# Value products by two matmuls instead of three, with the high and low operand side by side, in a hybrid attention block

**Profile.** One profiled execution on the slowest core, in us unless ns is written; L12 is line 12 of the kernel. 1 busy time (PEld: TensorE's weight loads), 2 busy tenths in 40 slices (PEclk: granted clock), 3 DMA queues, 4 the chain that ended last, 5 costly groups with the idle time before them and its releaser, 6 DMA issues.

```text
span 1909.0 us, 23987 instructions
## 1 busy us (share of the span) xinstructions
PE 1879.7 (98%) x8981; PEld 1617.2 (85%) x8981; DVE 1175.1 (62%) x1582; ACT 756.2 (40%) x1390; POOL 89.1 (5%) x150
## 2 busy tenths in 40 slices
PE   6999999999999999999999999999999999999999
PEld 5788999999998888888888787877888888888887
DVE  5635643554343588898424626468878787877675
ACT  5423532353234146312702413265545454544443
POOL 1101110111010010000100000000000000000000
PEclk9999999999999999999999999999999999999999
DMA  7321322143213111012102604222222222257543
GB/s 252 140 93 66 134 90 93 51 138 117 88 51 119 53 45 45 14 53 66 37 31 57 188 23 154 78 78 67 72 94 72 93 74 91 66 194 275 166 142 100
DMA packets 133974, 184.18 MB, mean 96 GB/s; under 512 B 15929, under 2 KB 63033, under 8 KB 133881
## 3 DMA queue, kind: packets, MB, share of 16 engines
q1 hardware_dynamic: 125817, 172.33, 27.7%
q10 hardware_dynamic: 8064, 10.59, 1.5%
HBM read 142.92 MB, written 39.96 MB: 96 GB/s over the span
## 4 chain that ended last, share of the span: by engine, by line
PE 92%; DVE 4%; DMA 1%; ACT 1%; SPq 1%; issue 1%; POOL 0%; ACTq 0%; DVEq 0%
PE psum L240 29%; PE psum L242 29%; PE psum L241 29%; PE psum L495 1%; PE psum L970 1%; DMA grp<-group_out 1%; DVE wlo L198 1%; DMA x_rows<-in_x 1%; DVE grp L1449 0%; PE psum L351 0%; DVE acc L889 0%; DVE acc_odd L889 0%; ACT grp L1467 0%; PE psum L1725 0%; PE psum L920 0%
## 5 line engine op out<-in xcount | busy, mean ns | idle before, releaser
L240 PE MATMUL psum<-whi,act_lo 128*128 128x512 f32 x768 | 314.9, 410 | 2.3 <-DVE act_lo L1508 0.9
L242 PE MATMUL psum<-whi,act_hi 128*128 128x512 f32 x768 | 304.5, 396 | 0.0
L241 PE MATMUL psum<-wlo,act_hi 128*128 128x512 f32 x768 | 304.4, 396 | 0.0
L240 PEld LDWEIGHTS psum<-whi,act_lo 128*128 128x128 f32 x768 | 194.9, 254 | 17.4 <-issue 2.1
L242 PEld LDWEIGHTS psum<-whi,act_hi 128*128 128x128 f32 x768 | 195.1, 254 | 15.4
L241 PEld LDWEIGHTS psum<-wlo,act_hi 128*128 128x128 f32 x768 | 196.0, 255 | 13.2
L240 PE MATMUL psum<-act_hi,wlo 128*128 128x512 f32 x512 | 202.2, 395 | 0.0
L242 PE MATMUL psum<-act_hi,whi 128*128 128x512 f32 x512 | 199.6, 390 | 0.0
L241 PE MATMUL psum<-act_lo,whi 128*128 128x512 f32 x512 | 199.3, 389 | 0.0
L193 ACT CAST whi<-stage 128x512 fp32r<-128x512 f32 x200 | 120.4, 622 | 173.8 <-PE psum L242 165.6
L198 DVE TENSOR_TENSOR wlo<-stage,whi 128x512 fp32r<-128x512 f32 x200 | 129.0, 685 | 94.7 <-ACT whi L193 93.9
(11 more groups left out here) (247 smaller groups left out, 3587.4 us busy)
## 6 DMA issues: line engine op xcount, KB each, us to landing
stage<-in_w_in SPq DMA_DIRECT2D x144, 256.0 KB, 4.0
u_raw<-in_w_up SPq DMA_DIRECT2D x44, 512.0 KB, 5.0
stage<-in_w_down SPq DMA_DIRECT2D x44, 256.0 KB, 4.2
w_sums<-stage SPq DMA_DIRECT2D x44, 256.0 KB, 2.5
gated_scratch<-g_buf SPq DMA_DIRECT2D x22, 512.0 KB, 2.6
gated<-gated_scratch SPq DMA_DIRECT2D x44, 256.0 KB, 3.6
d_raw<-w_sums SPq DMA_DIRECT2D x44, 256.0 KB, 2.6
d_raw<-in_w_down SPq DMA_DIRECT2D x33, 256.0 KB, 3.4
```

The costliest lines, as they stand in the source:

```text
L240: nc.tensor.matmul(dst, lhs[1], rhs[0], start=first, stop=False, skip_group_check=True)
L241: nc.tensor.matmul(dst, lhs[0], rhs[1], start=False, stop=False, skip_group_check=True)
L242: return nc.tensor.matmul(dst, lhs[0], rhs[0], start=False, stop=last, skip_group_check=True)
```

**Starting point.**

| what | before |
|---|---|
| median of 3 runs | 1910.48 us (1909.32 to 1911.99) |
| profiled execution, its own time | 1910.8 us |
| span of its profile | 1909.0 us |
| TensorE busy with matmuls | 1879.7 us (98%) |
| VectorE busy | 1175.1 us (62%) |
| ScalarE busy | 756.2 us (40%) |
| share of TensorE in the chain that ended last | 92% |
| granted TensorE clock | 0.998 |

**Computes.**

```python
# one head group; keys and values are the tile's own block of 128 and the block before it
scores = jnp.einsum("brnqhd,brnkhd->brnhqk", qb, kk).astype(jnp.float32) * (Dh ** -0.5) + bias
scores = jnp.where(mask[:, None], scores, -jnp.inf)
m = jnp.max(scores, axis=-1, keepdims=True)
p = jnp.exp(scores - m)
l = jnp.sum(p, axis=-1, keepdims=True)
o = jnp.einsum("brnhqk,brnkhd->brnqhd", p.astype(v.dtype), vv).astype(jnp.float32)
...
# memory cross-attention, 4 heads of 128
s = jnp.einsum("bshd,bmhd->bhsm", q, mk).astype(jnp.float32) * (HEAD_DIM ** -0.5)
p = jax.nn.softmax(s, axis=-1).astype(mv.dtype)
o = jnp.einsum("bhsm,bmhd->bshd", p, mv)
```

**Change tried.** High and low parts of keys, of values and of the cross-attention's probabilities are put side by side in one tensor. Where `three` made three matmuls of 128 columns, `two` makes one of 256 columns (high times high in one half of the result, high times low in the other) and one of 128 columns (low times high, added to the first half). The two halves are added when they leave PSUM: ScalarE copies the first half, VectorE adds the second. This is done for the value products of all Q tiles and of the first six X tiles, and for the scores of the narrow Q tiles, whose halves VectorE adds with the bias. A value result is now 1,024 columns wide and takes bank 7 and a second bank: bank 6 in the third group, elsewhere bank 2, which the head norm's transposes use too. The semaphore waits that this needs are added.

```diff
-        kT = [at("k_hi", off, [NH, S], F32R), at("k_lo", off + 16384, [NH, S], F32R)]
-        vT = [at("v_hi", off + 32768, [NT, CW], F32R), at("v_lo", off + 49152, [NT, CW], F32R)]
+        k_both = at("k_both", off, [2, NH, S], F32R)
+        v_both = at("v_both", off + 32768, [2, NT, CW], F32R)
+        kT, vT = ([a[:, part] for part in range(2)] for a in (k_both, v_both))
...
+        bact_raw = at("bact_raw", FREE + 16384, [FT, S])
...
-        x_pt = [at("x_pt_hi", FREE + 49152, [2 * NH * P], F32R), at("x_pt_lo", FREE + 53248, [2 * NH * P], F32R)]
+        x_pt_both = at("x_pt_both", FREE + 49152, [2, 2 * NH * P], F32R)
+        x_pt = [x_pt_both[:, part] for part in range(2)]
...
+                self.paired = kind == "Q" or kind == "X" and t < NT - 2
+                self.low_bank = 6 if kind == "Q" and g == NG - 1 else 2
+                self.narrow = kind == "Q" and self.width == P
...
+        def pair_bank(tl, h):
+
+            return psum[:, tl.low_bank if h < 2 else 7, h % 2 * 2 * P:(h % 2 + 1) * 2 * P].rearrange(
+                "p (z d) -> p z d", z=2)
+
+        def pair_parts(tl):
+
+            halves = (psum[:, b, :].rearrange("p (h z d) -> p h z d", h=2, z=2) for b in (tl.low_bank, 7))
+            return [(half[:, :, 0, :], half[:, :, 1, :]) for half in halves]
+
+        def two(pe, dst, one, both, other, first, last):
+
+            nc.tensor.matmul(dst, one, both, start=first, stop=False, skip_group_check=True)
+            return nc.tensor.matmul(dst[:, 0, :], other, both[:, 0, :], start=False, stop=last, skip_group_check=True)
...
+        def raw_tile(t):
+            return bact_raw[:, :, t * P:(t + 1) * P]
+
+        def pair_dst(tl):
+            return ob[:, tl.t % 2, :].rearrange("p (h d) -> p h d", h=NH) if tl.kind == "Q" else raw_tile(tl.t)
...
+                        if tiles[end - 1].kind == "X":
+                            pe.wait_ge(o_read, 2 * tiles[end - 3].a + 2)
...
+                    earlier = tile_of(part, i - 5, "QX")
+                    if earlier and earlier.paired:
+                        pe.wait_ge(o_read, 2 * earlier.a + 2)
...
-                        mm = three(pe, banks(3)[:, h * 256:h * 256 + tl.width], (tl.qT[0][:, h, :], tl.qT[1][:, h, :]),
-                                   (keys[0][:, h, :], keys[1][:, h, :]), True, True)
+                        dst = banks(3)[:, h * 2 * P:(h + 1) * 2 * P]
+                        if tl.narrow:
+                            mm = two(pe, dst.rearrange("p (z d) -> p z d", z=2), tl.qT[0][:, h, :],
+                                     k_both[:, :, h, c0:c0 + P], tl.qT[1][:, h, :], True, True)
+                        else:
+                            mm = three(pe, dst[:, 0:tl.width], (tl.qT[0][:, h, :], tl.qT[1][:, h, :]),
+                                       (keys[0][:, h, :], keys[1][:, h, :]), True, True)
...
-                    if tl.kind == "Q" or tl.t == 0:
-                        if tl.a >= 1:
-                            pe.wait_ge(o_read, tl.a)
-                    else:
+                    if tl.last and tl.kind == "X":
                         pe.wait_ge(b_lo, tl.t)
+                    elif tl.a >= 1:
+                        pe.wait_ge(o_read, 2 * tl.a)
+                    if tl.paired and tl.low_bank == 2:
+                        pe.wait_ge(hn_lo, max(other.n for other in tiles[:i] if other.kind != "V") + 1)
                     for h in range(NH):
                         for j in range(tl.width // P):
                             c = (h * tl.width // P + j) * P
                             probs = [half[:, c:c + P] for half in tl.pt]
+                            ends = j == 0, j == tl.width // P - 1
+                            if tl.paired:
+                                dst = pair_bank(tl, h)
+                                if tl.kind == "Q":
+                                    mm = two(pe, dst, probs[0], v_both[:, :, tl.t - tl.prev + j, h * HD:(h + 1) * HD],
+                                             probs[1], *ends)
+                                else:
+                                    vals = [half[:, j, h * HD:(h + 1) * HD] for half in mv]
+                                    mm = two(pe, dst, vals[0], x_pt_both[:, :, c:c + P], vals[1], *ends)
+                                continue
...
-                            mm = three(pe, psum[:, 7, h * HD:(h + 1) * HD], lhs, rhs, j == 0,
-                                       j == tl.width // P - 1)
+                            mm = three(pe, psum[:, 7, h * HD:(h + 1) * HD], lhs, rhs, *ends)
...
-                tl = tile_of(part, i - 4, "Q")
-                if tl:
+                tl = tile_of(part, i - 4, "QX")
+                if tl and tl.paired:
                     act.wait_ge(o_done, tl.a + 1)
-                    if tl.a >= 2:
+                    if tl.kind == "Q" and tl.a >= 2:
                         act.wait_ge(o_stored[tl.a % 2], per_tile * (tl.a // 2))
-                    nc.scalar.copy(ob[:, tl.t % 2, :], psum[:, 7, :]).then_inc(o_read, 1)
+                    if tl.kind == "X" and tl.t == 0:
+                        act.wait_ge(prod_done, FT)
+                    for b, (main, _) in enumerate(pair_parts(tl)):
+                        copied = nc.scalar.copy(pair_dst(tl)[:, 2 * b:2 * b + 2, :], main)
+                    copied.then_inc(o_read, 1)
...
+                    if tl.paired:
+                        act.wait_ge(o_read, 2 * tl.a + 2)
+                        src = raw_tile(tl.t)
+                    else:
+                        act.wait_ge(o_done, tl.a + 1)
+                        src = bank_channels(7)
+                    nc.scalar.copy(bact_tile(0, tl.t), src).then_inc(b_hi, 1)
...
-                        nc.vector.tensor_tensor(src, heads_scores[:, :, 0:tl.width], bias[:, :, 2 * P - tl.width:],
-                                                ALU.add).then_inc(s_read, 1)
+                        more = bias[:, :, 2 * P - tl.width:]
+                        if tl.narrow:
+
+                            nc.vector.tensor_tensor(src, heads_scores[:, :, P:2 * P], more, ALU.add).then_inc(cmb_step, 1)
+                            dve.wait_ge(cmb_step, NARROW.index(tl.a) + 1)
+                            more = src
+                        nc.vector.tensor_tensor(src, heads_scores[:, :, 0:tl.width], more, ALU.add).then_inc(s_read, 1)
...
+                tl = tile_of(part, i - 4, "QX")
+                if tl and tl.paired:
+                    dve.wait_ge(o_read, 2 * tl.a + 1)
+                    for b, (_, cross) in enumerate(pair_parts(tl)):
+                        dst = pair_dst(tl)[:, 2 * b:2 * b + 2, :]
+                        total = nc.vector.tensor_tensor(dst, cross, dst, ALU.add)
+                    total.then_inc(o_read, 1)
...
-                    nc.vector.tensor_tensor(bact_tile(1, tl.t), bank_channels(7), bact_tile(0, tl.t).bitcast(F32),
+                    nc.vector.tensor_tensor(bact_tile(1, tl.t), raw_tile(tl.t) if tl.paired else bank_channels(7),
+                                            bact_tile(0, tl.t).bitcast(F32),
...
```

More of the change, by code:

```diff
@@ L755, in build @@
         N_TILES = len(tiles)
+        NARROW = [tl.a for tl in tiles if tl.narrow]
         assert tiles[NT - 1].index == 2 * MT + NT - 1
@@ L775, in build @@
         per_tile = 2 * 16
+        cmb_step = sem("cmb_step")
+        def pair_bank(tl, h):
[7 more added lines that the diff above has]
+            return nc.tensor.matmul(dst[:, 0, :], other, both[:, 0, :], start=False, stop=last, skip_group_check=True)
         heads_scores = banks(3).rearrange("p (h c) -> p h c", h=NH)
@@ L1048, in tiles_act @@
                 if tl:
-                    act.wait_ge(o_read, tl.a + 1)
+                    act.wait_ge(o_read, 2 * tl.a + 2)
                     dst = rows_of(tl)
@@ L1054, in tiles_act @@
                         "p a h -> p (a h)")).then_inc(o_stored[tl.t % 2], 16)
-                tl = tile_of(part, i - 4, "Q")
-                if tl:
+                tl = tile_of(part, i - 4, "QX")
+                if tl and tl.paired:
                     act.wait_ge(o_done, tl.a + 1)
-                    if tl.a >= 2:
+                    if tl.kind == "Q" and tl.a >= 2:
                         act.wait_ge(o_stored[tl.a % 2], per_tile * (tl.a // 2))
-                    nc.scalar.copy(ob[:, tl.t % 2, :], psum[:, 7, :]).then_inc(o_read, 1)
+                    if tl.kind == "X" and tl.t == 0:
[3 more added lines that the diff above has]
+                    copied.then_inc(o_read, 1)
                 tl = tile_of(part, i - 4, "X")
                 if tl:
-                    act.wait_ge(o_done, tl.a + 1)
                     if tl.t == 0:
                         act.wait_ge(prod_done, FT)
-                    nc.scalar.copy(bact_tile(0, tl.t), bank_channels(7)).then_inc(b_hi, 1)
+                    if tl.paired:
+                        act.wait_ge(o_read, 2 * tl.a + 2)
+                        src = raw_tile(tl.t)
```

(6 more changed lines are left out.)

**Outcome.** The kernel now needs 1.6% more time.

The changed kernel takes 1940.57 us (median of 4 runs, 1938.21 to 1942.61) against 1911.10 us before (4 runs, 1909.32 to 1911.99): 29.5 us more, a ratio of 1.0155 (95% interval 1.0137 to 1.0173). The profiled execution's span went from 1909.0 to 1936.4 us, 27.4 us more.

The account below looks back on a forecast made before the run. The prediction took TensorE to set the pace in the attention windows: 32 us of waits against 25 us saved, about 6 us slower, so 1916 us, range 1902 to 1925.

Parts of the forecast that it names:

- Savings: Value products and narrow-tile scores: one matmul of three removed from 240 products, about 0.105 us each, 25 us saved.
- Waits: TensorE waits for q_lo or k_lo: about 9.5 us per first two groups and cross stage, plus 3; sum 32 us.
- the longest one in the cross stage: Cross stage, next weights split first: values wait from 746.68 to 751.06 us in the old trace, 4.4 us.
- The wait before the gate product: Cross stage: the third gate product waits for the last paired add, an estimated 3 us.
- The way to the other side: ScalarE and VectorE run earlier once TensorE waits; half the waits appear, ending near 1901 us; faster by over 0.2%: 0.25.

**Why the prediction had the direction right and the size wrong.**

**The main cause.** The changed kernel is 29.5 us slower because TensorE, which sets the pace, now waits for PSUM bank 2. The second half of most value results lies in the bank that the head norm's transposes use, so values wait until VectorE has emptied the norm's result, and the norm waits until ScalarE and VectorE have emptied the values'. With the value-side wait alone put into the kernel before, and none of the rest of the change, it took 1954.31 us against 1911.58 us. Two steps of the prediction failed: it made the waits about 12 us too small, and it left the clock behind them out of its sum, which was worth up to 13.7 us.

**The balance of the two spans, 27.4 us.** Saved by 240 pairs: 25. New idle time on TensorE: 29.6 before value products, 3.8 before norm transposes, 5.1 before a gate product, less 0.5 that was there before: 38.0. Overlap lost at about 22 waits, an estimate at 0.24 us each from the one iteration where an idle time of 0.84 us was a delay of 1.08 us: 5. Half clock behind waits: 13.7, of which 0.9 lies within waits already counted. In the first 60 us the clock cost 1.7 us less than before, and a later wait was 1.8 us shorter. That sums to 27 to 28.

**Savings: right.** 25 us from 0.34 us for three matmuls and 0.23 us for two. The changed kernel's pairs start 0.23 us apart. With pairs kept only where no bank is shared (84 of 240), the kernel took 1904.68 us against 1911.58 us: 6.9 us saved of 8.8 us counted, with 2.0 us of small new waits in its trace.

**Waits: right in kind, about 12 us too small.** The prediction read 32 us by setting the starts of value products against the end of the norm's low part (q_lo) in the old trace: 28.5 before value products, and an estimated 3 before a gate product. Less the 25 us saved it made this 6 us slower; its own terms give 7. By starts the waits come to about 44 us (38.5 of idle time, and by the estimate 5 of lost overlap). That against 25 us saved gives about 1930 us without the clock, so the direction was no luck, and by this estimate the waits alone already leave the range of 1902 to 1925 us.

For the value products the old trace was right about the wait by itself: put alone into the kernel before, it made 23.5 us of idle time at 19 places, about 28 with the overlap. In the changed kernel the same 19 places had 29.6 us of idle time, and the longest one in the cross stage, read as 4.4 us, was 5.7 us instead of 3.3 us. The old trace was read as if VectorE would keep its times, but adds of the change stand ahead of the norm's low part in VectorE's order; that they made the difference fits that order, though no run separates them from the pairs. The wait before the gate product was 5.1 us instead of 3. The other side of the shared bank, the norm's wait for the add, was put at nothing and took 3.8 us. Of this 3.2 us was one norm in the third group, for which the prediction had no waits: the new wait is made there although the bank is not shared. In the kernel with pairs kept only where no bank is shared, which leaves that wait out, other waits of 0.7 and 0.8 us stood in its place.

**The clock: missing from the sum.** The prediction counted a wait as its own length. Behind six of the new waits the granted clock stood at 0.50, 1.2 instead of 2.4 GHz, while TensorE worked again; the first pair behind the longest wait took 0.46 us instead of 0.23. In all that cost up to 13.7 us. With cross-attention back at three matmuls, two long waits and both half-clock stretches behind them vanished, and the time fell by 16.5 us to 1924.05 us although 5 us of savings were given up. The Trainium skill ("TensorE: Matmul & The Clock Gate", the section on what is actually happening) names the same two rates and says that the slow one is the idle state; the trace agrees on the two rates, with granted clocks of 0.50 and 1.00. Its section on HAM oscillation tells of a kernel in which waits for transfers of about 3 to 5 us bring the slow rate back ahead of the next matmuls. The trace agrees behind the wait of 5.69 us; here the clock also fell behind a wait of 1.72 us, which that example does not have.

**The way to the other side**, that only half of the waits would appear because the other engines run earlier once TensorE waits, did not happen. With the value-side wait alone, the waits of about 28 us (23.5 idle, the rest the estimate for overlap) stand against the 28.5 us read. When the half of each result in the unshared bank was made first, which hides up to 0.92 us of each wait, the kernel still took 1928.55 us, 12.0 us less than the changed kernel: the waits before value products fell by 13.3 us, but 4 us came back before the norm and the gate product.

**What to carry to other kernels.**

A matmul saved on the engine that sets the pace is worth its start distance, but a PSUM bank shared to make room for it puts two evacuations into that engine's order; read both, the one it waits for and the one it makes others wait for, and add the change's own new work to their times. Price a wait of TensorE above its length, for the clock may be at half behind it. Where a bank is free, the same change pays, if no wait is made that the free bank does not need: in the third group of the changed kernel one such wait took 3.2 us, with 1.7 us of half clock behind it, where 1.5 us of other waits stood without it; the pairs were counted to save 6.5 us there.

**What the runs showed of the hardware that was not expected.**

How long a wait was did not settle whether the clock fell behind it: in the changed kernel two waits of 1.72 us stood in the same place of two groups, and only the second (ending at 451.82 us) was followed by a granted clock of 0.50. In the kernel with the wait alone, the clock fell to 0.50 behind a wait of 1.34 us (ending at 187.16 us), and it also fell after one of 0.84 us (ending at 237.81 us), although TensorE had worked without a break for more than 2 us in between. Waits of the same 0.84 us in the changed kernel (ending at 197.77 and 208.89 us, for example) were not followed by it. The short wait in the kernel with the wait alone, and the stretch of 2 us in which the clock fell (granted clock 0.60, third figure from the end):

```profile
237.81 0.30 PE L240 MATMUL psum<-v_hi,pt_lo 128*128 128x128 f32 x1 [0.84 <-DVE q_lo L508]
...
240.00:242.00 2.00, 2.00 (x11) 1.74 (x10) 0.64 (x2) 1.92 (x8) 0.00 (x0) 0.60 0.12 46
```

That kernel had fewer and shorter idle times, 23.5 us against 38.5 us, and yet lost more to the clock, 17.1 us against 13.7 us; the runs do not show why.
